# Windowed attention inside a fused layer: distance factors on VectorE, denominators from summed key blocks, reciprocals spread by DMA

## What was changed

TensorE no longer adds the distances. ScalarE takes the exponential of the plain scores into an f32 scratch and, once a head, the exponentials of the scaled distances; VectorE multiplies the two into the bf16 weights. VectorE also adds up, for each query block, its three key blocks (ES, 128x1024, called esum), and four matmuls of 256 columns with blocks of ones (BLK) give the denominators as a 4 by 256 table. One reciprocal per head works on 128x256. The reciprocals go by DMA to a row in DRAM and come back broadcast to 128 partitions; GpSimd multiplies them by silu(z) (rbz), and VectorE multiplies the values by that (pvm). A head is now spread over four slots; the cross attention is handled alike. The last eight z chunks move behind slot 13, since the scratch lies where they are written, and part of vb is woven with the last slots.

```diff
@@ slot_side: one head's side work is spread over four slots
-        pv = [[(k, i - 2, s) for k in ("den", "pv")] for s in range(2)]
...
+        den = [("den", i - 2)]
...
+    if 3 <= i <= 14:
+        pv = [[("rbz", i - 3), ("pv", i - 3, 0), ("pv", i - 3, 1)], [("pvm", i - 3, 0), ("pvm", i - 3, 1)]]
...
+    q = len(sc) // 2
+    last = [("esum", i - 1)] if 1 <= i <= 12 else [("cesum", i - 13)] if 13 <= i <= 16 else []
+    if i >= 15:
+        return pv[0] + pv[1] + sc[:q] + den + sc[q:] + last
+    return pv[0] + sc[:q] + den + sc[q:q + 1] + pv[1] + sc[q + 1:] + last
@@ steps: z chunks 24 to 31 move behind slot 13, vb of k=0 is woven into slots 16 to 18
-    for ch in range(32):
+    for ch in range(24):
...
-    for i in range(16):
+    for i in range(19):
         yield from weave(slot_main(tt, i), slot_side(i))
+        if i == 13:
+            for ch in range(24, 32):
+                for s in range(2):
+                    yield ("z", ch, s)
@@ pe_program
-                        pe.matmul(psb(b, n), lhsT=IDT[:], rhs=ND[:, nd0:nd0 + n], start=True, stop=True)
...
-                                            start=False, stop=True, skip_group_check=True)
+                                            start=True, stop=True)
...
+                    elif kind in ("den", "cden"):
+                        b = take("pv", (kind, tt, step[1]))
+                        pe.wait_ge(es_set, 16 * tt + (12 if kind == "cden" else 0) + step[1] + 1)
+                        for j in range(4):
+                            ins = pe.matmul(psb(b, 256), lhsT=BLK[:, j, :],
+                                            rhs=ES[:, 2 * j:2 * j + 2, :].rearrange("p b q -> p (b q)"),
+                                            start=(j == 0), stop=(j == 3))
+                        ins.then_inc(full[b], 1)
+                    elif kind == "pv":
                         h, s = step[1:]
                         g = h // 3
-                        b = take("pv", (kind, tt, h, s))
-                        if kind == "den":
-                            pe.wait_ge(*DONE[("sc", tt, h, 4 if s == 0 else 7)])
+                        b = take("pv", ("pv", tt, h, s))
+                        pe.wait_ge(decayed, 96 * tt + 8 * h + (6 if s == 0 else 8))
                         for i, (j, eap, o, n) in enumerate(pv_parts(tt, h, s)):
-                            lhsT = ONES[:] if kind == "den" else vblk(tt, j)[:, g * 128:(g + 1) * 128]
...
@@ act_program, sc: exponentials go to one of three f32 buffers
+                            act.activation(out=dec_of(h), in_=ND[:], func=AF.Exp,
+                                           scale=slopes[h]).then_inc(dec_set, 1)
+                        if npk >= 3:
+                            act.wait_ge(decayed, npk - 2)
                         act.wait_ge(*FULL[nm])
-                        act.activation(out=e_buf(h)[:, e0:e0 + n], in_=psb(BANK[nm], n), func=AF.Exp,
-                                       scale=slopes[h]).then_inc(evict[BANK[nm]], 1)
+                        act.activation(out=ef_of(npk)[:, 0:n], in_=psb(BANK[nm], n), func=AF.Exp,
+                                       scale=SCALE_A).then_inc(evict[BANK[nm]], 1)
...
@@ dve_program
+                    elif kind == "sc":
...
+                        dve.scalar_tensor_tensor(out=Et[:, e0:e0 + n], in0=ef_of(npk)[:, 0:n], scalar=3.0e38,
+                                                 in1=dec_of(h)[:, nd0:nd0 + n], op0=ALU.min,
+                                                 op1=ALU.mult).then_inc(decayed, 1)
+                        npk += 1
+                    elif kind == "esum":
...
+                        dve.tensor_tensor(out=ES[:, 1:8, :], in0=three(512, 2, 8), in1=three(256, 2, 8),
+                                          op=ALU.add).then_inc(dve_own, 1)
+                        dve.tensor_tensor(out=ES[:, 0, :], in0=three(128, 1, 1),
+                                          in1=three(0 if tt else 384, 1, 1), op=ALU.add).then_inc(dve_own, 1)
...
+                        dve.tensor_tensor(out=ES[:, lo - 1:7, :], in0=ES[:, lo - 1:7, :],
+                                          in1=three(384 * lo, lo, 7), op=ALU.add)
+                        dve.tensor_tensor(out=ES[:, 7, :], in0=ES[:, 7, :], in1=three(2944, 8, 8),
+                                          op=ALU.add).then_inc(es_set, 1)
                     elif kind == "den":
...
-                        for q in range(2):
-                            dve.reciprocal(out=rr[:, q * 256:(q + 1) * 256],
-                                           in_=rr[:, q * 256:(q + 1) * 256]).then_inc(dve_own, 1)
...
+                        dve.reciprocal(out=IV[:, h % 2, :], in_=IV[:, h % 2, :]).then_inc(inv_set, 1)
+                    elif kind == "pvm":
                         h, s = step[1:]
...
+                        dve.wait_ge(rbz_set, 12 * tt + h + 1)
+                        dve.tensor_tensor(out=ot_slab(h, s), in0=psb(BANK[nm], 512),
+                                          in1=rb_of(h)[:, s * 512:(s + 1) * 512],
                                           op=ALU.mult).then_inc(evict[BANK[nm]], 1)
...
@@ pool_program: the weight stream follows the steps, with rbz in between
+                    if step[0] == "rbz":
+                        h = step[1]
+                        pool.wait_ge(row_in[h % 2], 16 * (8 * tt + h // 2 + 1))
+                        pool.wait_ge(*DONE[("z", tt, h, 1)])
+                        pool.tensor_tensor(out=rb_of(h), in0=rb_of(h), in1=OT[:, h * 1024:(h + 1) * 1024],
+                                           op=ALU.mult).then_inc(rbz_set, 1)
+                    for n in freed.get(now, ()):
+                        pool.wait_ge(*LAST[n - NSLOT][1])
+                        load(n)
@@ sp_program: reciprocals out as one row, back over all partitions
+                    elif kind in ("den", "cden"):
...
+                        sp.dma_start(out=row_d[h % 2:h % 2 + 1, :].rearrange("o (j q) -> (o j) q", q=256),
+                                     in_=IV[0:128:32, h % 2, :]).then_inc(row_out[h % 2], 16)
+                        sp.wait_ge(row_out[h % 2], 16 * (nth + 1))
+                        if kind == "den" and h >= 2:
+                            sp.wait_ge(*DONE[("pv", tt, h - 2, 1)])
...
+                        sp.dma_start(out=rb_of(h),
+                                     in_=row_d[h % 2:h % 2 + 1, :].broadcast_to([128, 1024])).then_inc(row_in[h % 2], 16)
```

More of the change, by code:

```diff
@@ L38, in alibi_slopes @@
     return [float(v) for v in s]
[L41 to L66, removed]
 QB0 = [max(1, j - 1) for j in range(10)]
@@ L88, in slot_main @@
     if i >= 16:
-        return []
+        first, last = ((0, 8), (8, 20), (20, 32))[i - 16]
+        return [("vb", 0, n // 4, n % 4) for n in range(first, last)]
     if i >= 12:
@@ L100, in slot_side @@
 def slot_side(i):
-    sc, pv = [], []
+    sc, den, pv = [], [], [[], []]
     if 1 <= i <= 12:
@@ L107, in slot_side @@
     if 2 <= i <= 13:
-        pv = [[(k, i - 2, s) for k in ("den", "pv")] for s in range(2)]
+        den = [("den", i - 2)]
     elif 14 <= i <= 17:
[L110 to L114, removed]
+        den = [("cden", i - 14)]
+    if 3 <= i <= 14:
+        pv = [[("rbz", i - 3), ("pv", i - 3, 0), ("pv", i - 3, 1)], [("pvm", i - 3, 0), ("pvm", i - 3, 1)]]
+    elif 15 <= i <= 18:
+        c = i - 15
+        pv = [[("cpv", c, 0, 0), ("cpv", c, 0, 1)],
+              [("cpvm", c, 0, 0), ("cpvm", c, 0, 1), ("cpv", c, 1, 0), ("cpv", c, 1, 1), ("cpvm", c, 1, 0),
+               ("cpvm", c, 1, 1)]]
+    q = len(sc) // 2
[3 more added lines that the diff above has]
+    return pv[0] + sc[:q] + den + sc[q:q + 1] + pv[1] + sc[q + 1:] + last
 def steps(tt):
@@ L201, in steps, with chunks_of @@
             yield ("out", c, tb)
+def chunks_of(step):
+    kind = step[0]
+    if kind in ("k0", "k1", "kt"):
+        return [("k", step[1])]
+    if kind in ("v", "vk"):
+        return [("v", 0, step[2] if kind == "v" else step[2] // 4)]
+    if kind == "z":
+        ch = step[1]
+        return [("za", ch) if ch < 12 else ("zb", ch - 12) if ch < 24 else ("zc", ch - 24)]
+    if kind == "kh":
+        return [("k", step[1], "halo")]
+    if kind == "vh":
+        return [("v", 0, q, "halo") for q in range(4)]
+    if kind in ("q", "kvk", "ub"):
+        return [(kind, step[1])]
+    if kind == "qc":
+        return [("qc", 2 * step[1] + step[2])]
+    if kind == "kvv":
+        return [("kvv", step[1], step[3])]
+    if kind == "vb":
+        return [("vb", step[1], step[3])]
+    if kind == "g":
+        return [("g", step[2], step[1])]
+    if kind == "b":
+        return [("br", step[1], ((0, 12, 24)[step[2]] + 4 * step[4]) // 16)]
+    if kind == "out":
+        return [("out", step[1], q) for q in range(4)]
+    return []
+STREAM = list(dict.fromkeys((tt, n) for tt in range(2) for step in steps(tt) for n in chunks_of(step)))
+CHUNK = {e: i for i, e in enumerate(STREAM)}
```

(118 more changed lines are left out.)

132 lines of the change are left out of this document (71 added, 61 removed).

## The program it belongs to

```python
# branch A: 12 query heads, 4 key heads, keys at most 128 away, a distance bias and a sink per head
scores = einsum(q, k_blocks n-1, n, n+1) / sqrt(128) - slope[h] * dist     # dist > 128: -1e30
probs  = softmax(concat([scores, sink[h]]))[..., :-1]
o_a    = (probs @ v_blocks) * silu(z_a)
# branch C: 4 heads of width 256 over 256 memory tokens
o_c    = softmax(q_c @ k_mem / sqrt(256)) @ v_mem * silu(z_c)
# branch B (gMLP), merge gates, output projection, residual and RMSNorm: not touched
```

## Where the time went without the edit

| what | value |
|---|---|
| median of 3 runs | 2758.02 us (2757.48 to 2760.75) |
| profiled execution, its time | 2783.92 us |
| span of its slowest core | 2782.4 us (cores from 2753.9 to 2782.4) |
| granted TensorE clock, cores 0 to 3 / 4 to 7 | 0.984 / 0.994 |
| TensorE busy | 2740.1 us, 98% |
| VectorE, ScalarE, GpSimd busy | 862.9, 624.9, 204.4 us |
| chain that ended last | TensorE 97% |

### One profiled run, no edit

One profiled execution on the slowest core, in us unless ns is written; L12 is line 12 of the kernel. 1 busy time (PEld: TensorE's weight loads), 2 busy tenths in 40 slices (PEclk: granted clock), 3 DMA queues, 4 the chain that ended last, 5 costly groups with the idle time before them and its releaser, 6 DMA issues.

```text
span 2782.4 us, 34563 instructions; the slowest of 8 cores (2753.9 to 2782.4 us)
## 1 busy us (share of the span) xinstructions
PE 2740.1 (98%) x13217; PEld 1285.3 (46%) x13217; DVE 862.9 (31%) x1232; ACT 624.9 (22%) x1185; POOL 204.4 (7%) x389
## 2 busy tenths in 40 slices
PE   7999999999999999999999999999999999999997
PEld 3444565444444444444444444554444444444443
DVE  5330066642611112211440002767153111111124
ACT  3221244343111111110121113544311111111112
POOL 1000101000000000000000000000000000000000
PEclk8999999999999999999989999999999999999998
DMA  9744655535355554445995443222543444444474
GB/s 210 153 76 76 110 89 93 81 54 91 69 106 106 106 99 76 76 76 100 268 211 100 77 77 61 46 50 35 89 78 64 78 77 78 76 78 77 78 191 144
DMA packets 77151, 270.12 MB, mean 97 GB/s; under 512 B 8640, under 2 KB 8896, under 8 KB 75712
## 3 DMA queue, kind: packets, MB, share of 16 engines
q0 software_dynamic: 55440, 201.74, 43.6%
q1 hardware_dynamic: 21552, 66.17, 7.5%
HBM read 452.82 MB, written 16.78 MB: 169 GB/s over the span
## 4 chain that ended last, share of the span: by engine, by line
PE 97%; DVE 1%; DMA 1%; issue 1%; ACT 0%; DVEq 0%; SPq 0%; ACTq 0%
PE ps L422 91%; PE ps L576 2%; PE ps L556 1%; PE ps L564 1%; PE ps L612 1%; DMA OT<-xs 1%; PE ps L596 0%; DVE OT L1128 0%; PE ps L634 0%; DVE hT L872 0%; ACT HX L850 0%; DVE OT L1106 0%; ACT SM L854 0%; ACT HX L701 0%; PE ps L662 0%
## 5 line engine op out<-in xcount | busy, mean ns | idle before, releaser
L422 PE MATMUL ps<-hT,RG 128*128 128x512 bf16 (+1 forms) x7296 | 1643.5, 380 | 2.7 <-ACT AR L804 1.9
L422 PEld LDWEIGHTS ps<-hT,RG 128*128 128x128 bf16 x7296 | 712.7, 98 | 829.4 <-issue 25.3
L422 PE MATMUL ps<-OT,RG 128*128 128x512 bf16 x2048 | 458.3, 379 | 0.0
L1074 DVE TENSOR_TENSOR GN<-ps,GN 128x512 f32<-128x512 f32 x192 | 132.6, 691 | 834.1 <-PE ps L422 830.9
L1143 POOL DMA_DIRECT2D RG<-wall x384 | 203.6, 535 | 2504.4 <-PE ps L422 2439.1
L833 ACT ACTIVATE GN<-ps 128x512 f32<-128x512 f32 x192 | 114.6, 597 | 922.5 <-PE ps L422 922.5
L422 PEld LDWEIGHTS ps<-OT,RG 128*128 128x128 bf16 x2048 | 200.2, 98 | 240.7
L982 DVE RECIPROCAL GN<-GN 128x256 f32<-128x256 f32 x96 | 161.5, 1724 | 391.2 <-ACT GN L783 391.2
L422 PE MATMUL ps<-RG,AR 128*128 128x512 bf16 x1056 | 244.5, 398 | 0.7 <-DVE AR L1081 0.7
L422 PE MATMUL ps<-RG,hT 128*128 128x512 bf16 x1008 | 224.0, 380 | 0.0
L422 PEld LDWEIGHTS ps<-RG,AR 128*128 128x128 bf16 x1056 | 107.0, 101 | 137.9 <-issue 54.1
(11 more groups left out here) (140 smaller groups left out, 1115.4 us busy)
## 6 DMA issues: line engine op xcount, KB each, us to landing
RG<-wall POOLq DMA_DIRECT2D x384, 512.0 KB, 6.9
OT<-xr SPq DMA_DIRECT2D x16, 1024.0 KB, 17.8
y<-OT SPq DMA_DIRECT2D x32, 512.0 KB, 2.8
OT<-xs SPq DMA_DIRECT2D x8, 1024.0 KB, 11.9
HX<-xr SPq DMA_DIRECT2D x16, 512.0 KB, 4.6
OT<-xt SPq DMA_DIRECT2D x16, 512.0 KB, 25.1
OT<-xh SPq DMA_DIRECT2D x4, 512.0 KB, 7.7
OT<-mt SPq DMA_DIRECT2D x4, 512.0 KB, 14.2
```

The lines of the kernel that those rows point to most:

```text
L422: ins = pe.matmul(psb(b, n), lhsT=lhsT, rhs=rhs, start=(i == 0), stop=(i == total - 1))
L1074: dve.tensor_tensor(out=acc if br == 0 else gate, in0=psb(BANK[nm], 512), in1=gate, op=ALU.mult).then_inc(evict[BANK[nm]], 1)
```

## Forecast, written ahead of the run

TensorE was taken to bound the kernel: 2758 us less 53.4 for removed columns plus 12 for losses (some 8 in heads, 3 cross attention, about 1 start) gave 2717. It predicted 2716 us, 2702 to 2734.

## Timing with the edit

The kernel now needs 0.83% less time.

The changed kernel takes 2735.93 us (2735.3 to 2737.27), the kernel before 2758.02 us. In one of the four executions of the kernel before (3026.69 us), and in a few of later kernels, half of the chip's cores got a lower granted clock, and all medians and ratios here leave such executions out. The ratio is 0.9917, with a 95% interval from 0.9904 to 0.993: about 23 us, or 0.8%, faster. The forecast was 2716 us in a range from 2702 to 2734, so the direction was right, the gain less than half of the computed 53 us of matmul columns, and the time just outside the range.

The account below looks back on a forecast made before the run.

Parts of the forecast that it names:

- The columns: TensorE, distance and denominator matmuls: net 128,000 columns fewer at 0.417 ns each, 53.4 us off.
- VectorE as the next limit: Tile 1 heads: VectorE again has 9.7 us of work per head, TensorE's slot shrinks from 12.0 to 9.8 us, nearly no slack.
- 8 us of loss in the heads of tile 1: Tile 1 heads: 0.5 to 1 us lost in each of twelve slots, some 8 us.
- VectorE keeps up in tile 0: Tile 0 heads: the memory projections lengthen the slots, so VectorE keeps up; no loss was counted.
- The round trip: Reciprocal row to DRAM and back: waits for it and GpSimd counted within VectorE's slack, without a price of their own.
- the way to the other side: Row trip, GpSimd's product and VectorE's order chained: 24 slots of 15 us, not 9.8 to 11.5, about 2800 us; slower: 0.03.
- The cross attention: Cross attention: its reciprocals are needed at the very start of the next slot, 3 us lost.
- the sum: Whole kernel: 2758 - 53.4 + 12 = 2717 us, with losses of some 8, 3 and about 1 us at the start.

## Afterwards

### Why the prediction was wrong in its size

The main cause of the measured outcome, first. Taking 128,000 matmul columns off TensorE, which had no idle time in the attention stages, was worth 53 us by the price of a column, and the kernel gained 23, because TensorE now waits for the reciprocals' trip to DRAM and back. With nothing waiting for that row, heads and cross attention, and the transfers, products and multiplications still done, the kernel took 2716.3 us instead of 2735.9: the row costs 19.6 us of the missing 30. On a core in the middle it costs less, 15.5 us (median span 2728.3 against 2712.8 us). The rest arises because the row's landing differs from core to core and the time is that of the slowest: the cores of one execution lay 8.5 to 13.3 us apart, and 2.3 to 5.4 us with nothing waiting for the row.

- **The columns: the mechanism holds.** The prediction priced a column at 0.417 ns and took the full 53.4 us off. With the waits for the row and the distance exponential's place out of the way, the kernel took 2714.6 us, a gain of 43 of the 53 us (45 by the ratio), and 6.3 us of the remaining 8 to 10 are small waits that its trace shows. So the price is right to within the 2 to 4 us that stay unexplained.
- **VectorE as the next limit: the step that failed.** The prediction saw VectorE's 9.7 us of work in a slot of 9.8 us, expected 8 us of loss in the heads of tile 1, and said that VectorE keeps up in tile 0. It was the other way round. In tile 0 TensorE idled 13 us between 270 and 430 us, with VectorE about half busy: 8.2 us of it for the row, with VectorE itself standing for the row, and 4.9 us for ScalarE. In tile 1 TensorE's waits for VectorE, at the values and the sums, were 4.0 us on the slowest core and 0.7 to 2.3 us on the others, and about half of the 4.0 us was the row again. VectorE's products there took 0.55 us, not 0.61, and a slot 10.2 us where nothing waited.
- **The round trip was named and not priced.** The prediction wrote that the waits for the DMA and GpSimd were "included" in the slack, and put the full chain only into the way to the other side. With the row not waited for in the heads, the kernel took 2726.2 us, so there alone it cost 9.8 us. One trip in tile 0 was 1.9 us out, 12.3 us back and 2.1 us on GpSimd; from the denominators' matmuls to the freed bank it took 19.9 us, and TensorE stood still after 17.5 us. The kernel before had the hint: from 330 to 430 us its DMA engines were already 0.60 to 0.62 busy in the mean with weights.
- **Contention decides it in tile 0.** Between 276 and 450 us the weight queue's packets took 65% of the DMA engines' time and the row's median landing was 6.9 us; the three landings of 10.9 to 12.3 us, each issued just behind a burst of weight loads, made the three waits. With a quarter of the weight bytes in those heads the median landing was 4.8 us. A single execution took 2726.9 us, as much as the kernel whose heads don't wait for the row at all (2726.2), and over all its cores at the full granted clock the median span was 2720.1 us, as much as in that kernel (2720.3). By the Trainium skill, "DMA: Bandwidth & Descriptors", Queues, rings and completion order, each DMA engine goes round between the queues that have work, a whole packet at a time; the longer landing beside a full weight queue agrees with that, but no run here shows the packet order.
- **The cross attention: 3 us expected, 9.8 measured.** The reason was as forecast: the row is due at the start of the next slot. In tile 1 the chain took 9.6 us from the denominators' matmuls to the freed bank, with a landing of only 4.2 us, and TensorE stood still after 8.2 us. The size was off. The waits seen in the changed kernel are 3.9 to 5.1 us, and they grew to 4.6 to 10.3 us once the heads before it ran faster.
- **ScalarE was not in the sum.** The exponential of the distances, 0.94 us ahead of each head's first scores, stood in front of the evictions of two score banks and made TensorE wait 5.5 us. Moved behind the fifth pack of the head before, 2.2 us of wait were left and the time fell by only 1.5 us, to 2734.5 us. With nothing waiting for the row the same move gave 1.8 us. Why not more of the 3.3 us came through stays open.
- **The holds by GpSimd cost little.** VectorE's products took up to 2.5 us instead of 0.55 while GpSimd's product ran. With that product cut to 128x8, and the row not waited for in the heads, the time was 2724.3 us instead of 2726.2, inside the spread of either, and the median core 2718.2 instead of 2720.3 us. So it is about 2 us at most there. One held sum, 2.16 us instead of 0.22, is the wait of 0.7 us at the denominators in tile 1.
- **Some of the loss is the clock.** On the slowest core, after a wait of 3.3 us in tile 0 the granted clock was 0.83 for 10 us, and after one of 3.2 us in the cross attention it was 0.66:

```profile
560.00:570.00 10.00, 8.47 (x28) 3.29 (x29) 6.27 (x9) 3.65 (x8) 0.00 (x0) 0.66 0.16 32
```

So some 5 us went beside the waits themselves. Read in windows of 10 us, the kernel before (cores 4 to 6) and the kernel with nothing waiting for the row (cores 0 and 5) show no such stretch between 60 and 2690 us. The mean granted clock was 0.991 to 0.994 on the cores after, 0.994 on cores 4 to 7 before, and 0.993 to 0.995 with no wait for the row.

### What to carry to other kernels

When work leaves the engine that sets the end, price the latency of its new path as well as the busy time of each engine on it: list every hand-over from the producer to the wait that frees a buffer, and compare the sum with the slots that lie between. Take a DMA's landing time from the stretch where it will run, and take the longest as well as the median: beside the weight stream it was 6.9 us in the median and 12.3 us at the longest here, against 3.3 us at best. The waits in tile 0 came from three long landings. A wait removed in one stage may come back in the next, so the stages are to be tested together.

### What the runs showed of the hardware

In these traces a VectorE instruction with two SBUF inputs is held until GpSimd's tensor product ends. The timeline of the changed kernel, VectorE, two products that take 1.0 us when nothing runs beside them:

```profile
1672.79 2.59 DVE L1039 SCALAR_TENSOR_TENSOR AR<-OT 128x384 bf16<-128x384 f32 x2 [0.29 <-ACT OT L820]
```

and GpSimd at the same time:

```profile
1672.37 2.12 POOL L1253 TENSOR_TENSOR GN<-GN,OT 128x1024 f32<-128x1024 f32 x1 [5.00 <-DMA GN<-row]
```

VectorE's first product starts 0.42 us into GpSimd's 2.12 us, and the pair ends 1.6 us late. The Trainium skill, "SBUF — State Buffer", Who interferes with whom, states that a VectorE instruction with two SBUF inputs contends with a GpSimd instruction that reads SBUF, and that the one that issues first keeps the shared ports for its whole length while the other is blocked; the trace agrees, also for the bf16 sums (L1055, 0.62 us alone, 2.36 us at 331.30 us beside a product from 330.97 us).

The landing of one and the same 512 KB broadcast went from 3.3 to 12.3 us within one execution, and the 4 KB write ahead of it took from 1.6 to 5.5 us.
